# An encoder block on eight cores: memory tokens normed and turned ahead of the last gate product, in token columns no longer read, and a reordered instruction list

**Trace summary.** One profiled execution on the slowest core, in us unless ns is written; L12 is line 12 of the kernel. 1 busy time (PEld: TensorE's weight loads), 2 busy tenths in 40 slices (PEclk: granted clock), 3 DMA queues, 4 the chain that ended last, 5 costly groups with the idle time before them and its releaser, 6 DMA issues.

```text
span 516.9 us, 6739 instructions; the slowest of 8 cores (512.4 to 516.9 us)
## 1 busy us (share of the span) xinstructions
PE 490.0 (95%) x2599; PEld 404.7 (78%) x2599; DVE 424.2 (82%) x472; ACT 350.1 (68%) x420; POOL 87.2 (17%) x78
## 2 busy tenths in 40 slices
PE   2799999999999999999999699999999999999995
PEld 1797898778778878898877498787879868888884
DVE  1679998889899969997999969477854798988986
ACT  3858766576646565855768977746765688777774
POOL 0112003332952065419010000000000000000000
PEclk9999999999999999999999989999999999999999
DMA  8974393445715953295778991649987999999951
GB/s 172 328 232 152 131 306 113 164 162 153 287 51 185 224 191 134 94 231 198 257 262 263 358 288 42 238 160 310 341 255 254 342 308 330 349 336 330 340 178 42
DMA packets 18672, 117.47 MB, mean 227 GB/s; under 512 B 2192, under 2 KB 2640, under 8 KB 5968
## 3 DMA queue, kind: packets, MB, share of 16 engines
q1 hardware_dynamic: 18496, 116.77, 69.6%
q10 hardware_dynamic: 144, 0.26, 0.1%
HBM read 116.47 MB, written 0.56 MB: 226 GB/s over the span
## 4 chain that ended last, share of the span: by engine, by line
PE 87%; DMA 4%; DVE 4%; ACT 3%; issue 1%; SPq 0%; DVEq 0%; ACTq 0%
PE ps L379 25%; PE ps L383 24%; PE ps L382 24%; DMA ring<-w_all_dram 2%; PE ps L692 2%; DMA late<-mem_dram 2%; PE ps L736 2%; PE ps L712 1%; PE ps L706 1%; PE ps L855 1%; PE ps L870 1%; PE ps L626 1%; ACT w_hi L355 1%; PE ps L959 1%; ACT work L1247 1%
## 5 line engine op out<-in xcount | busy, mean ns | idle before, releaser
L361 DVE TENSOR_TENSOR ring<-ring,w_hi 128x2048 fp32r<-128x2048 f32 x69 | 158.7, 2307 | 39.5 <-ACT w_hi L355 39.2
L355 ACT ACTIVATE w_hi<-ring 128x2048 fp32r<-128x2048 f32 x69 | 132.1, 1919 | 32.8 <-PE ps L383 25.2
L379 PE MATMUL ps<-tokens,w_hi 128*128 128x512 f32 (+2 forms) x288 | 102.9, 357 | 5.2 <-DVE tokens L2012 3.1
L382 PE MATMUL ps<-tokens,w_hi 128*128 128x512 f32 (+2 forms) x288 | 99.7, 346 | 0.0
L383 PE MATMUL ps<-tokens,ring 128*128 128x512 f32 (+2 forms) x272 | 95.2, 350 | 0.0
L1247 ACT ACTIVATE work<-ps 128x512 f32<-128x512 f32 (+3 forms) x88 | 47.4, 553 | 58.4 <-PE ps L383 28.8
L2098 DVE SCALAR_TENSOR_TENSOR work<-work,taps,work 128x512 f32<-128x512 f32 (+1 forms) x96 | 77.2, 808 | 2.9 <-POOL work L1889 0.3
L379 PE MATMUL ps<-w_hi,work 128*128 128x512 f32 (+1 forms) x166 | 66.0, 397 | 0.7 <-DVE work L2000 0.6
L379 PEld LDWEIGHTS ps<-tokens,w_hi 128*128 128x128 f32 x288 | 55.9, 194 | 12.9 <-DVE ring L346 2.6
L383 PE MATMUL ps<-w_hi,work 128*128 128x512 f32 (+1 forms) x166 | 64.9, 391 | 0.0
L382 PEld LDWEIGHTS ps<-tokens,w_hi 128*128 128x128 f32 x288 | 55.9, 194 | 6.8 <-issue 0.7
(11 more groups left out here) (210 smaller groups left out, 833.4 us busy)
## 6 DMA issues: line engine op xcount, KB each, us to landing
ring<-w_all_dram SPq DMA_DIRECT2D x69, 1024.0 KB, 8.1
late<-w_all_dram SPq DMA_DIRECT2D x14, 1024.0 KB, 8.8
tokens<-w_all_dram SPq DMA_DIRECT2D x11, 1024.0 KB, 14.1
work<-sums_dram SPq DMA_DIRECT2D x8, 512.0 KB, 9.1
work<-w_all_dram SPq DMA_DIRECT2D x4, 1024.0 KB, 18.6
work<-x_all_dram SPq DMA_DIRECT2D x4, 512.0 KB, 9.7
ring<-w_all_dram SPq DMA_DIRECT2D x2, 512.0 KB, 10.6
late<-g_ssm_dram SPq DMA_DIRECT2D x1, 1024.0 KB, 8.2
```

The lines of the kernel that those rows point to most:

```text
L355: act.activation(m.w_hi[:, u % NR_HI], m.raw[SLOT[u]], ACT.Copy).then_inc(sem["w_hi_ready"], 1)
L361: dve.tensor_tensor(m.w_lo[SLOT[u]], m.raw[SLOT[u]], m.w_hi[:, u % NR_HI].bitcast(F32), ALU.subtract).then_inc(sem["w_lo_dve"], 1)
L379: mm = pe.matmul(out, l_hi, r_hi, start=start, stop=False)
L382: pe.matmul(out, l_hi, r_lo, start=False, stop=False)
```

**Timings so far.**

| what | before |
| --- | --- |
| time, median of 3 runs | 532.84 us (520.70 to 539.86) |
| the profiled execution's own time, and its span | 518.69 us, 516.9 us |
| spans of the 8 cores | 512.4 to 516.9 us |
| TensorE matmul busy | 490.0 us (95%) |
| VectorE busy | 424.2 us (82%) |
| ScalarE busy | 350.1 us (68%) |
| GpSimd busy | 87.2 us (17%) |
| DMA, mean over the span | 227 GB/s, 117.47 MB |

**Reference program.**

```
u = rms_norm(x);  q, k, v, z, xBC, dt, gates = split(u @ w_in)
xBC = silu(conv5(xBC) + b);  xs, B, C = split(xBC)          # depthwise, then split
branch A: windowed attention (|t-s| <= 128), 16 heads of 64, ALiBi, sink
branch B: Mamba-2 scans both ways over chunks of 128, * silu(z), rms_norm
x += (sigmoid(gA) * (A @ W_A) + sigmoid(gB) * (B @ W_B)) @ w_out
mn = rms_norm(mem)                                           # 256 memory tokens
x += cross_attention(rms_norm(x) @ w_q, mn @ w_k, mn @ w_v) @ w_o   # 4 heads of 256
x += (silu(u2 @ w_g) * (u2 @ w_u)) @ w_down, u2 = rms_norm(x)       # 2816 hidden
y = rms_norm(x)
```

**Modification.**

- The unit of memory tokens stands ahead of the last gate unit (own columns, half 1 of tile 3), and so takes an ordinary ring slot. The former gain slot joins the ring at the first unit of memory keys.
- `mem_hi` and `mem_lo` are the last 256 columns (slots right and far) of the tokens' high and low parts, which the gate products do not read. The keys and the values of the memory take the first 256 columns.
- The signal that the memory's slot is free comes from the first matmul of the last gate product, no longer from that of the first memory key.
- The tile of B is turned for the three other slots alone: the own chunk of B is not turned.
- The units of W_B for group g-2 stand singly, one behind each of the two x units of group g.
- The steps of all five engines are put in a new order: tokens 0 to 2 load ahead of the identity, the gain and the first weights; the memory steps run among scores, gates and softmax; `turn_hidden` and the units of the FFN trade places here and there.

```
-        if g >= 2:
-            u += [("wb", g - 2, 0), ("wb", g - 2, 1)]
+        if g >= 2:
+            u.append(("wb", g - 2, 0))
         u.append(("x", g, 1))
...
+        if g >= 2:
+            u.append(("wb", g - 2, 1))
...
+    u += [("gate", n, h) for n in range(4) for h in range(2)][:-1] + [("mem",), ("gate", 3, 1)]
     u += [("wb", GROUPS - 1, 0), ("wb", GROUPS - 1, 1)]
-
-    u.append(("mem",))
...
-JOINS = {U["mem",]: ("gain", [NR_RAW]), U["mk", 3]: ("turned_y", [NR_RAW + 1]),
+JOINS = {U["mk", 0]: ("gain", [NR_RAW]), U["mk", 3]: ("turned_y", [NR_RAW + 1]),
...
-    m.mem_hi, m.mem_lo = r.take(KT, MEM, split=True), r.take(KT, MEM, split=True)
-    m.k_mem = r.take(KT, MEM)
-    m.v_mem = r.take(MB, D)
+    m.mem_hi, m.mem_lo = m.u_hi[:, :, SEQ - MEM:], m.u_lo[:, :, SEQ - MEM:]
+    r.again()
+    left_hi, left_lo = r.take(KT, SEQ), r.take(KT, SEQ)
+    m.k_mem = left_hi[:, :, 0:MEM]
+    m.v_mem = left_lo[:, :, 0:MEM].rearrange("p (t c) n -> p t c n", t=MB)
...
-        for s in range(SLOTS):
+        for s in OTHERS if i == XT else range(SLOTS):
             mm = pe.transpose(ps[:, 4, s * P:(s + 1) * P], src[:, s], ident)
...
-            channels(k, u, 0, m.mem_hi, m.mem_lo, slice(0, MEM), behind=sem["w_used"] if i == 0 else None)
+            channels(k, u, 0, m.mem_hi, m.mem_lo, slice(0, MEM))
...
     TensorE's list, from gate 2,1 on:
     own_columns("gate", 2, 1)
-    turn_y(3)
-    scores(0, 4)
+    scores(0, 6)
     own_columns("gate", 3, 0)
-    own_columns("gate", 3, 1)
-    scores(0, 6)
-    branch(3, 0)
-    scores(1, 0)
-    branch(3, 1)
     turn_memory(0, 0)
     turn_memory(0, 1)
+    scores(1, 0)
     turn_memory(1, 0)
+    scores(1, 2)
     turn_memory(1, 1)
-    scores(1, 2)
+    own_columns("gate", 3, 1)
+    branch(3, 0)
+    turn_probs(0, 0)
+    turn_probs(0, 1)
+    scores(1, 4)
+    turn_probs(0, 2)
+    branch(3, 1)
     memory_keys(0, 0)
     memory_keys(0, 1)
...
     VectorE's list, from gate 3,0 on:
+    unit("gate", 3, 0)
     read_score(6)
+    memory_rstd()
     read_score(7)
     scale_memory(0)
+    scale_memory(1)
+    maxima(0, 1)
     read_score(8)
     rest_memory(0, 0)
     rest_memory(0, 1)
+    read_score(9)
+    unit("gate", 3, 1)
...
```

More of the change, by code:

```diff
@@ L486, in sync_program @@
     tokens(0)
+    tokens(1)
     load_identity()
     load_token_gain()
-    tokens(1)
-    first_half()
     tokens(2)
+    unit("x", 0, 0)
     load_taps()
     tokens(3)
-    unit("x", 0, 0)
+    first_half()
     unit("x", 0, 1)
+    load_constants()
+    load_step_weights()
     unit("q", 0, 0)
-    load_rows()
-    load_constants()
     unit("q", 1, 0)
-    load_step_weights()
     unit("q", 0, 1)
     unit("q", 1, 1)
+    load_rows()
     unit("bc", 0)
     unit("z", 0, 0)
+    load_reach()
     unit("z", 0, 1)
+    unit("x", 1, 0)
     unit("x", 1, 1)
-    load_reach()
-    unit("x", 1, 0)
     unit("bc", 1)
+    load_branch_gain()
     unit("z", 1, 0)
+    unit("z", 1, 1)
     store_sums()
@@ L542, in sync_program @@
     unit("gate", 3, 0)
+    unit("mem")
+    load_memory_gain()
     unit("gate", 3, 1)
@@ L550, in sync_program @@
     unit("mk", 2)
+    load_gain("g_cross", 0)
     unit("mk", 3)
+    unit("wa", 1)
     unit("wa", 0)
+    unit("wa", 3)
+    unit("mv", 0)
+    load_resid()
     unit("wa", 2)
-    unit("wa", 1)
-    load_gain("g_cross", 0)
-    unit("wa", 3)
     unit("wo", 0)
-    unit("mv", 0)
     unit("wo", 1)
+    unit("wo", 3)
+    unit("mv", 1)
     unit("wo", 2)
-    unit("mv", 1)
-    load_resid()
-    unit("wo", 3)
     unit("wq", 0)
     unit("wq", 1)
+    unit("wq", 3)
     unit("wq", 2)
     unit("mv", 2)
-    unit("wq", 3)
+    load_gain("g_ffn", 2)
     unit("mv", 3)
     unit("wc", 1)
+    unit("wc", 0)
+    unit("gu", 0, 0)
     unit("wc", 2)
[L572 to L575, removed]
     unit("gu", 3, 1)
     unit("wc", 3)
-    unit("gu", 2, 0)
-    unit("down", 0)
+    unit("gu", 0, 1)
+    unit("down", 1)
+    unit("gu", 1, 1)
     unit("gu", 1, 0)
-    unit("gu", 1, 1)
-    unit("down", 2)
     unit("gu", 3, 0)
     unit("gu", 2, 1)
+    unit("gu", 2, 0)
+    unit("gu", 4, 1)
+    unit("down", 0)
     unit("gu", 4, 0)
-    unit("down", 1)
+    unit("down", 2)
+    unit("down", 3)
     unit("gu", 5, 1)
-    unit("gu", 4, 1)
     unit("gu", 5, 0)
@@ L645, in own_columns @@
             mm = product(pe, out, (m.u_hi[:, kt, own], m.u_lo[:, kt, own]), w.parts(u, i * BANK, (i + 1) * BANK),
-                         kt == 0, kt == KT - 1)
+                         kt == 0, kt == KT - 1,
+                         sem["w_used"] if i == 0 and (name, n, h) == ("gate", 3, 1) else None)
         mm.then_inc(sem["w_used"], 1)
@@ L1010, in tensor_program @@
     turn_tokens(1)
+    turn_tokens(2)
+    project_early(1, 0)
+    turn_tokens(3)
     project_early(0, 0)
-    turn_tokens(2)
-    turn_tokens(3)
     project_early(0, 1)
-    project_early(1, 0)
     project_early(1, 1)
     project(0, 2)
+    conv_turn(0, 0)
     project(0, 3)
+    step_sizes()
     own_columns("q", 0, 0)
-    step_sizes()
-    conv_turn(0, 0)
+    turn_step_sizes()
     own_columns("q", 0, 1)
-    turn_step_sizes()
     own_columns("q", 1, 0)
-    turn_query(0)
     own_columns("q", 1, 1)
     project(0, 4)
+    turn_query(0)
+    project(0, 5)
     conv_turn(0, 1)
-    project(0, 5)
+    own_columns("z", 0, 0)
+    own_columns("z", 0, 1)
     conv_turn(0, 2)
+    project(1, 0)
+    conv_turn(0, 3)
+    running_sums()
+    conv_turn(0, 4)
     turn_query(1)
-    own_columns("z", 0, 0)
-    running_sums()
-    own_columns("z", 0, 1)
     turn_sums()
-    conv_turn(0, 3)
-    project(1, 0)
-    conv_turn(0, 4)
     project(1, 1)
@@ L1042, in tensor_program @@
     project(1, 3)
+    states(0, 1)
+    offsets(0, 0)
+    states(0, 2)
     conv_turn(1, 0)
-    states(0, 1)
-    states(0, 2)
+    correlate(0)
     project(1, 4)
-    correlate(0)
-    offsets(0, 0)
     conv_turn(1, 1)
+    project(1, 5)
     offsets(0, 1)
+    own_columns("z", 1, 0)
     conv_turn(1, 2)
-    project(1, 5)
-    own_columns("z", 1, 0)
     own_columns("z", 1, 1)
@@ L1057, in tensor_program @@
     project(2, 0)
-    conv_turn(1, 4)
     turn_y(0)
     project(2, 1)
+    conv_turn(1, 4)
     branch(0, 0)
+    project(2, 2)
+    project(2, 3)
     states(1, 0)
+    branch(0, 1)
     states(1, 1)
     correlate(1)
-    branch(0, 1)
+    conv_turn(2, 0)
+    offsets(1, 0)
+    project(2, 4)
     states(1, 2)
[L1067 to L1071, removed]
     project(2, 5)
-    offsets(1, 1)
     conv_turn(2, 1)
@@ L1077, in tensor_program @@
     own_columns("z", 2, 1)
+    conv_turn(2, 3)
+    offsets(1, 1)
     diagonal(1)
-    conv_turn(2, 3)
+    conv_turn(2, 4)
     project(3, 0)
-    conv_turn(2, 4)
+    turn_y(1)
+    states(2, 0)
     project(3, 1)
-    turn_y(1)
     states(2, 1)
-    states(2, 0)
     branch(1, 0)
-    states(2, 2)
+    project(3, 2)
     correlate(2)
     offsets(2, 0)
+    conv_turn(3, 0)
+    states(2, 2)
+    project(3, 3)
     branch(1, 1)
-    project(3, 2)
-    conv_turn(3, 0)
-    project(3, 3)
+    conv_turn(3, 1)
@@ L1094, in tensor_program @@
     project(3, 4)
+    project(3, 5)
+    own_columns("z", 3, 0)
+    diagonal(2)
     offsets(2, 1)
[L1096 to L1099, removed]
     conv_turn(3, 2)
     own_columns("z", 3, 1)
+    conv_turn(3, 3)
     keys(0)
+    conv_turn(3, 4)
     turn_y(2)
-    conv_turn(3, 3)
     keys(1)
-    conv_turn(3, 4)
+    states(3, 0)
     branch(2, 0)
-    states(3, 0)
+    states(3, 1)
+    correlate(3)
+    states(3, 2)
+    offsets(3, 0)
     branch(2, 1)
-    correlate(3)
@@ L1111, in tensor_program @@
-    offsets(3, 0)
+    offsets(3, 1)
     values(0)
-    states(3, 1)
     values(1)
     own_columns("gate", 0, 0)
-    states(3, 2)
+    diagonal(3)
     own_columns("gate", 0, 1)
-    offsets(3, 1)
-    diagonal(3)
+    scores(0, 0)
     own_columns("gate", 1, 0)
-    scores(0, 0)
+    turn_y(3)
+    scores(0, 2)
     own_columns("gate", 1, 1)
-    scores(0, 2)
+    scores(0, 4)
     own_columns("gate", 2, 0)
     own_columns("gate", 2, 1)
-    turn_y(3)
-    scores(0, 4)
+    scores(0, 6)
     own_columns("gate", 3, 0)
-    own_columns("gate", 3, 1)
@@ L1145, in tensor_program @@
-    turn_probs(0, 2)
-    memory_keys(1, 1)
     turn_probs(0, 3)
     scores(1, 6)
+    turn_probs(0, 4)
+    memory_keys(1, 0)
+    memory_keys(1, 1)
+    turn_probs(0, 5)
+    turn_probs(1, 0)
     memory_keys(2, 0)
-    turn_probs(0, 4)
-    turn_probs(0, 5)
+    turn_probs(1, 1)
+    attend(0)
     memory_keys(2, 1)
[L1153 to L1156, removed]
     turn_probs(1, 2)
     turn_probs(1, 3)
-    memory_keys(3, 1)
+    memory_keys(3, 0)
     turn_probs(1, 4)
@@ L1586, in scalar_program @@
     unit("z", 0, 0)
-    read_turned(0, 0)
     read_query(1)
-    read_turned_query(0)
     unit("z", 0, 1)
     read_tile(0, 4)
+    read_turned(0, 0)
+    read_tile(0, 5)
+    read_turned_query(0)
+    unit("x", 1, 0)
     read_turned(0, 1)
-    read_turned_query(1)
```

(308 more changed lines are left out.)

224 lines of the change are left out of this document (102 added, 122 removed).

**Forecast.** It took TensorE to bound the kernel, with VectorE nearly as full. Memory waits 3, clock 1 and transposes 0.4 us summed to 4.4 us, taking 518.69 us to 514 us, between 508 and 529 us.

**After the run.** The edit saved 0.87% of the run time.

The changed kernel takes 0.9913 of the time of the kernel before, with a 95% interval of 0.9884 to 0.9942: 0.87% less, some 4.5 us. Its four timed runs were 515.54 to 533.35 us with a median of 520.67; the kernel before had 519.82 to 539.86 and 526.77 beside it.

A forecast was written before the change was run, and what follows sets the result against it.

The forecast's parts named there:

- The bound: Whole kernel: TensorE bounds it, busy 490.0 of 516.9 us; VectorE nearly as full around the memory tokens, 37.07 of 40 us.
- The waits of the memory stage: From 280 to 320 us, around the memory tokens: 3 us of TensorE's 4.8 us idle time gained.
- The clock: Behind the memory stage's idle time: granted clock at 0.93 of full speed, worth up to 1.8 us, 1 us of it gained.
- The transposes: On TensorE: four transposes fewer, worth 0.4 us.
- The rest of the order: Moving W_B's units and the FFN's steps: no work changes and TensorE has next to no idle time there to win.
- The start: First loads, with TensorE's 10.3 us wait for the first scaled tokens: new order worth nothing, give or take 1 us.
- The sum and the level: Whole kernel: 3 + 1 + 0.4 = 4.4 us, about 0.9%, off the profiled execution's 518.69 us, giving some 514 us.
- The way to the other side: From 40 to 280 us: VectorE makes TensorE wait 1 us in a dozen places, ending about 530 us; slower: 0.10.

The follow-up runs named there:

- the rear alone: The kernel before up to gate 2,1, and from there to the end the changed kernel; 1.0006 (0.9984 to 1.0028) of the time of the kernel before.
- the front alone: The changed kernel up to gate 2,1, and from there to the end the kernel before; 1.0029 (0.9994 to 1.0065) of the time of the kernel before.

**Why the prediction was right and wrong.**

The main cause of the measured 0.87% is the stage of the memory tokens, from 255 to 330 us: TensorE waits 3.0 us there on the mean core of the profiled execution, and 4.65 us before. The spans of all cores with a mean granted clock above 0.98, over all executions, give the size: their mean ends 3.1 us earlier (512.3 us, before 515.4). The waits (1.65 us) and four transposes fewer (about 0.4 us) are 2 us of that. TensorE's clock falls less in the stage, which is worth at most 1.1 us (a missing share of 0.2 us per core, before 1.3), but it falls more behind the start, so over the whole span at most 0.65 us are gained (3.0 us missing, before 3.7). Of the remaining 1 us, between 0.4 and 1 us is therefore not accounted for. The slowest core, which sets the time, gains more, from 518.3 to 513.9 us in the mean, the latter of three executions alone. It takes both halves of the change: with only the part from the last gates on changed the kernel took 1.0006 of the time before, with only the part ahead of them changed 1.0029. With both, TensorE gets past the first turned memory tokens 3.0 us earlier than with the rear alone, though it comes to the stage only 0.6 us earlier.

The step of the prediction that failed most is the base of its level: it took its 4.4 us off the 518.69 us of one good execution, and forecast 514 us, where the changed kernel's median was 520.67 us. Of the terms in its sum, the waits of the memory stage were mis-sized, 3 us where 1.65 us were measured, and the order of all other steps was put at nothing, where the gain does not come without it.

- **The bound.** The prediction said that TensorE bounds the kernel and that VectorE is nearly as full around the memory tokens. The runs bear it out: moving one 1.7 us maximum on VectorE behind three other steps took 2.7 us of the 3.1 us back on the mean core.
- **The waits of the memory stage.** It counted 3 of 4.8 us as gained. The term was too large by a factor of about two: 1.2 us on the profiled cores (4.84 to 3.68 us idle), 1.65 us on the mean core. Loading the memory 9.4 us earlier brings no shorter chain (7.1 us from the landing to the end of the scaling, in both kernels), and the turning steps still wait for VectorE. With the memory part of the change alone TensorE waited 4.8 us in the stage, no less than before.
- **The clock.** It counted 1 us of 1.8. At most 1.1 us were gained in that window, but 1.8 us per core were missing from 16 to 40 us instead, a place where it expected nothing. That the size in the window fits is luck in part: the 1.8 us were read from one core, and the term lies between 0.2 and 3.8 us in the kernels that differ in the order of steps. Nor is the missing share a price: with the new start alone it was 5.7 us over the span in place of 3.7, and the mean core ended within 0.2 us of the kernel before.
- **The transposes.** 0.4 us was counted and is not contradicted; no run took that part alone.
- **The rest of the order.** It gave nothing to the order elsewhere, since TensorE had next to no idle time to win there. That step failed too. The order ahead of the last gates wins next to nothing in its own stretch, but without it the rear gained nothing and TensorE still waited 3.2 us for low parts of weight units. That it works by when VectorE comes to the memory steps is the likeliest reading, and was not tested by itself.
- **The start.** "Worth nothing, give or take 1 us" holds for the start alone (515.6 us on the mean core beside 515.4). In the changed kernel the old start costs 0.7 us on the mean core: 0.9942 in place of 0.9913, with intervals that overlap. The 10.3 us that it called the largest single wait are the sum of two waits; the longest is 9.4 us. Nothing in the sum hangs on it.
- **The sum and the level.** The sum said 4.4 us or 0.9%, and 0.87% was measured. That agreement is luck: the waits gave about half of their term, and the slowest core gained more than the mean core, which was not in the sum. The level of 514 us was wrong as a forecast of the median. It was taken off one good execution of 518.69 us, and beside the median of before as it then stood, 532.84 us, it stands for a gain of 3.5%, four times what came. The changed kernel's median was 520.67 us and its best run 515.54 us. The same 4.4 us should have been taken off the median, or the change been given as a ratio alone.
- **The way to the other side.** Gaps in a dozen places from 40 to 280 us did not come in the changed kernel: its rows are at 40.00 of 40 us from 40 to 240 us and at 38.75 from 240 to 280. But a wrong order was a real danger, in another place: a seam of old and new steps made the kernel with the memory part alone take 523.85 us.

What stays open: the last 0.4 to 1 us of the mean core's gain; how much of the slowest core's gain is the clock and how much the start, since both vary from execution to execution; and why the old FFN steps lost time behind the new memory part.

**What to carry to other kernels.**

Where two engines are both nearly full, a wait that is taken away on one can come back at the next place where the other is late. Here it did: moving one step of VectorE took 0.8 us of waits away and brought 2.1 us at another place. A place to look is where the second engine idles ahead of the stage (here 2.5 us for scores). Changes of order are to be judged by whole lists as well as part by part: two halves that gain nothing alone gained 0.9% together. Read all cores, read the granted clock over the whole span and not only where the waits are, and take a gain of a few microseconds as a ratio of like executions rather than as a level.

**What the runs showed that was not expected.**

Kernels whose waits in the memory stage differ by a microsecond or two differ much in how many cores' clocks fall there: with 3.0 us of waits (the changed kernel) one core of eight fell, with 4.2 us (the maximum moved) all eight, with 4.65 us (before) four and with 5.7 us (the front alone) seven; with the old start in the changed kernel, 2.9 us of waits, it was still four. So the length of the waits alone does not decide it. No run separated what else does.

The new order of the start brings a fall of the clock that the old one does not have: from 16 to 40 us on 19 of 32 cores in four kernels with it, on 1 of 32 in four without. Yet a lower granted clock did not cost in proportion. With the new start alone the mean granted clock of undisturbed cores was 0.989, with the old 0.993, and the spans were 515.6 and 515.4 us.
